# A trunk step on one core: the second FFN starts its seven-product units one tile earlier, and VectorE's work around three boundaries is reordered

## The diff under test

FFN2 begins with one plain tile instead of two, so it has one more unit. In front of it the order on ScalarE and VectorE changes: `high_gate` of the first unit goes ahead of the root of the mean squares; VectorE copies the mean squares from PSUM to `us`, forms the first unit's four weight sums while ScalarE makes the root, and `rms(3)` reads the copy on both engines; `low_sums` stands between the two hidden halves. In FFN1, `low_sums(0)` goes ahead of the hidden half of block 7. The 24 matrix steps are spread differently: before, 18 were in the third group's gate/up blocks and one behind each of the down blocks 0 to 5; now 16 are in the gate/up blocks and one is behind each of the 8 down blocks.

```diff
-        HK, PLAIN = KD // 2, {(1, 0): 4, (2, 0): 2, (1, 2): FGROUPS[2]}
+        HK, PLAIN = KD // 2, {(1, 0): 4, (2, 0): 1, (1, 2): FGROUPS[2]}
...
 # TensorE, FFN2
             dense(n0, 0, KD, xh, xl, ready=(x_lo, 24), inside=(lambda: rms(3), KD - 3))
-            for b in range(1, 4):
-                dense(n0 + b, b % 2, KD, xh, xl)
+            dense(n0 + 1, 1, KD, xh, xl)
...
 # ScalarE
             def rms(m):
                 e.wait_ge(ss, m + 1)
-                mark(e.activation(R[:], bank(4, T), ACT.Ln, bias=eps[:]), "act_own")
+                if m == 3:
+                    e.wait_ge(S("mean_ok"), 1)
+                mark(e.activation(R[:], us[:] if m == 3 else bank(4, T), ACT.Ln, bias=eps[:]), "act_own")
                 e.activation(R[:], R[:], ACT.Exp, scale=-0.5).then_inc(rt, 1)
...
-            for b in range(4):
-                i = b // 2
-                if b == 0:
-                    rms(3)
-                    tokens_high(KD - 1, base=4 * HK)
-                conv(n0 + b + 2)
-                if b == 2:
-                    high_gate(FIRST_FFN2)
-                elif b == 3:
-                    high_sums(FIRST_FFN2)
-                hidden(i, n0 + b, b % 2, groups[FFN2])
+            high_gate(FIRST_FFN2)
+            rms(3)
+            tokens_high(KD - 1, base=4 * HK)
+            high_sums(FIRST_FFN2)
+            for b in range(2):
+                hidden(0, n0 + b, b, groups[FFN2])
...
 # VectorE
+                if m == 3:
+                    e.wait_ge(ss, 4)
+                    CP(us[:], bank(4, T)).then_inc(S("mean_ok"), 1)
+                    e.wait_ge(S("mean_ok"), 1)
+                    for j in (S1, S2, S3, S4):
+                        sum_of(j, FIRST_FFN2)
                 e.wait_ge(rt, m + 1)
-                newton(R[:], bank(4, T), gs[:], "r_ready")
+                newton(R[:], us[:] if m == 3 else bank(4, T), gs[:], "r_ready")
...
             def third_group(i, n, par):
                 plain_low(i, n, par, groups[4])
-                matrix_step(3 * i + par)
-                if par:
-                    matrix_step(3 * i + 2)
+                first = 2 * i + par + (max(0, i - 2) if not par else max(0, i - 1))
+                matrix_step(first)
+                if not par and i >= 2:
+                    matrix_step(first + 1)
 
             def third_down(i, n, par):
                 normed(groups[5])(i, n, par)
-                if 2 * i + par < 6:
-                    matrix_step(18 + 2 * i + par)
+                matrix_step(16 + 2 * i + par)
...
             for n in range(8):
+                if n == 7:
+                    low_sums(0)
                 e.wait_ge(mm_done, seq(n) + 3)
                 hidden(n // 2, n, n % 2, groups[0])
...
-                elif n == 7:
-                    low_sums(0)
                 plain_low(n // 2, n, n % 2, groups[0])
...
 # VectorE, FFN2
-            for b in range(4):
-                n, i, g = n0 + b, b // 2, groups[FFN2]
+            g = groups[FFN2]
+            rms(3)
+            for b in range(2):
+                e.wait_ge(mm_done, seq(n0 + b) + 3)
+                hidden(0, n0 + b, b, g)
                 if b == 0:
-                    rms(3)
-                    conv(n + 2)
-                    tokens_low(KD - 1, base=KD)
-                e.wait_ge(mm_done, seq(n) + 3)
-                hidden(i, n, b % 2, g)
-                if b:
-                    conv(n + 2)
-                if b == 3:
                     low_sums(FIRST_FFN2)
-                plain_low(i, n, b % 2, g)
-                if b == 2:
-                    for j in (S1, S2, S3, S4):
-                        sum_of(j, FIRST_FFN2)
+            tokens_low(KD - 1, base=KD)
+            plain_low(0, n0 + 1, 1, g)
```

## The program it belongs to

```
h = x + 1/2 * SwiGLU_a(RMSNorm(x))          # FFN1
u = RMSNorm(h);  P = u @ W_in               # GLA heads and S5 groups
h = h + concat(GLA out, S5 out) @ W_out
h = h + CrossAttn(RMSNorm(h), memory K/V)
h = h + 1/2 * SwiGLU_b(RMSNorm(h))          # FFN2
y = RMSNorm_final(h)

def rms_norm(x, g): return x * rsqrt(mean(x*x) + EPS) * g
def swiglu(x, w_gu, w_down):
    g, u = split(x @ w_gu, 2);  return (silu(g) * u) @ w_down
```

## The kernel as it stood

| what | value |
|---|---|
| time, median of 3 | 1297.46 us (1296.92 to 1297.63) |
| the profiled execution's own time | 1296.79 us |
| its span in the profile | 1295.0 us |
| TensorE (PE) busy | 1270.0 us, 98%, 10275 matmuls |
| weight loads (PEld) busy | 1230.6 us, 95% |
| VectorE (DVE) busy | 861.3 us, 67% |
| ScalarE (ACT) busy | 527.3 us, 41% |
| GpSimd (POOL) busy | 350.0 us, 27% |
| share of the chain that ended last | PE 89%, DVE 6%, ACT 2%, issue 2% |

### One profiled run, no edit

How to read it: one execution, slowest core, us unless ns; L and a number is a source line. 1 busy time by engine, 2 the same in 40 slices (tenths; PEclk the granted TensorE clock), 3 DMA queues, 4 the chain that set the end, 5 groups by cost and what they waited for, 6 DMA issues and landing times.

```text
span 1295.0 us, 24300 instructions
## 1 busy us (share of the span) xinstructions
PE 1270.0 (98%) x10275; PEld 1230.6 (95%) x10275; DVE 861.3 (67%) x1056; ACT 527.3 (41%) x797; POOL 350.0 (27%) x409
## 2 busy tenths in 40 slices
PE   7999999999999999999999999999999999999997
PEld 6999999999999999999999997599999999999997
DVE  4987379844789736558565537478895589637952
ACT  6544145521223422565443224246453255414543
POOL 0025623276896202000002100032230133102321
PEclk9999999999999999999999999999999999999998
DMA  6232233263213442125423656322233323223221
GB/s 185 81 89 82 82 98 98 82 131 88 83 55 85 90 91 63 53 66 153 120 83 97 203 204 225 133 82 79 84 96 85 98 82 99 83 83 96 86 62 73
DMA packets 227148, 129.95 MB, mean 100 GB/s; under 512 B 22240, under 2 KB 221392, under 8 KB 227024
## 3 DMA queue, kind: packets, MB, share of 16 engines
q1 hardware_dynamic: 223168, 123.37, 33.4%
q10 hardware_dynamic: 3872, 5.04, 1.1%
HBM read 121.42 MB, written 5.78 MB: 98 GB/s over the span
## 4 chain that ended last, share of the span: by engine, by line
PE 89%; DVE 6%; ACT 2%; issue 2%; DMA 0%; SPq 0%; DVEq 0%; ACTq 0%
PE PS L723 86%; PE PS L1315 1%; DVE wl L1967 1%; DVE xl L2076 1%; DMA AR<-in_x_prompt 0%; PE PS L791 0%; ACT wh L1453 0%; DVE PS L2055 0%; ACT gua L1599 0%; DVE PS L2221 0%; DVE Hs L2376 0%; PE PS L1401 0%; DVE gua L2151 0%; PE PS L1293 0%; PE PS L933 0%
## 5 line engine op out<-in xcount | busy, mean ns | idle before, releaser
L1453 ACT ACTIVATE wh<-raw 128x1024 fp32r<-128x1024 f32 (+1 forms) x128 | 132.2, 1033 | 377.0 <-PE PS L723 376.9
L723 PE MATMUL PS<-yh,wh 128*128 128x288 f32 x960 | 206.1, 296 | 2.5 <-DVE yl L2164 1.6
L723 PE MATMUL PS<-yl,wh 128*128 128x288 f32 x960 | 205.0, 295 | 0.0
L723 PE MATMUL PS<-yh,wl 128*128 128x288 f32 x960 | 205.0, 295 | 0.0
L1967 DVE TENSOR_TENSOR wl<-raw,wh 128x1024 fp32r<-128x1024 f32 (+1 forms) x128 | 160.1, 1251 | 62.6 <-ACT wh L1453 61.3
L723 PE MATMUL PS<-xh,wh 128*128 128x288 f32 x768 | 171.7, 305 | 0.3 <-DVEq L2146 0.2
L723 PE MATMUL PS<-xh,ARr 128*128 128x288 f32 x768 | 169.5, 296 | 0.3
L723 PE MATMUL PS<-xh,wl 128*128 128x288 f32 x768 | 164.9, 297 | 0.0
L723 PE MATMUL PS<-xl,wh 128*128 128x288 f32 x768 | 164.8, 296 | 0.0
L723 PEld LDWEIGHTS PS<-yh,wh 128*128 128x128 f32 x960 | 154.0, 188 | 4.2 <-DVE yl L2164 1.8
L723 PEld LDWEIGHTS PS<-yh,wl 128*128 128x128 f32 x960 | 154.3, 188 | 0.0
(11 more groups left out here) (370 smaller groups left out, 2217.0 us busy)
## 6 DMA issues: line engine op xcount, KB each, us to landing
raw<-in_w_ffn_gu SPq DMA_DIRECT2D x88, 512.0 KB, 3.9
raw<-in_w_ffn_down SPq DMA_DIRECT2D x32, 512.0 KB, 4.0
raw<-in_w_in SPq DMA_DIRECT2D x16, 512.0 KB, 4.1
raw<-in_w_ckv SPq DMA_DIRECT2D x16, 512.0 KB, 3.9
raw<-in_w_ffn_down SPq DMA_DIRECT2D x16, 384.0 KB, 3.4
Hs<-in_cache_mem_k SPq DMA_DIRECT2D x6, 1024.0 KB, 7.0
raw<-in_w_out SPq DMA_DIRECT2D x8, 512.0 KB, 4.0
raw<-in_w_cq SPq DMA_DIRECT2D x8, 512.0 KB, 5.1
```

The lines of the kernel that those rows point to most:

```text
L723: return e.matmul(out, lhsT, rhs, start=start, stop=stop, **kw)
L1453: e.activation(wh[:, n % 2, 0:K * P], raw[:, n % 4, 0:K * P], ACT.Copy).then_inc(w_hi, 1)
```

## Expected

TensorE sets the end nearly everywhere, a 288-column matmul about every 131 ns, so only dropped matmuls and its waits count. The terms 3.0 - 0.3 + 0.2 give +2.9, so 1300.4 us, likely 1298.0 to 1302.2.

## Timing with the edit

The kernel needs nearly the same time, 0.31% more.

| | time, median | runs |
|---|---|---|
| before | 1297.63 us (1296.87 to 1299.55) | 7 |
| after | 1301.67 us (1300.51 to 1304.10) | 7 |

The ratio is 1.0031, 95% interval 1.0019 to 1.0042: about 4 us slower. The profiled execution after took 1301.67 us, its span is 1299.9 us against 1295.0.

What follows compares the result with a forecast made beforehand.

Steps and rivals of the forecast that it cites:

- the S5 term: Behind FFN1's last down group: TensorE waits 4.4 us for matrix step 23, less waits that end elsewhere; net +3.0 us.
- credits: Waits expected to end: 0.8 us for wl before the down group, about 0.7 of 1.0 us for Hs copies.
- the credit of 0.7 for the copies: Of TensorE's 1.0 us of waits for VectorE's Hs copies, about 0.7 goes because VectorE is then free.
- FFN1, -0.3 us: FFN1's first unit: low_sums fits idle VectorE time, but 1.4 of the 1.7 us wait returns one product later.
- FFN2, +0.2 us: In front of FFN2's first unit: 1.8 us more waiting as more work shares two blocks, against 1.6 saved.

## Review

### Why the prediction was right, with its main term at less than half its size

**The main cause, as forecast.** The change puts the last S5 matrix step behind VectorE's work for the last of eight down blocks, and TensorE's next work waits for that step. TensorE stood idle 5.15 us there, and worked at half clock afterwards. Moving the matrix steps alone took the kernel from 1295.95 to 1303.21 us (6.2 us slower by the ratio, 1.0048, interval 1.0035 to 1.0061); the whole change with the steps put back took 1295.68 us, ratio 0.9996 (0.9987 to 1.0004). The forecast was 2.9 us slower in all, the measured difference 4.0 (ratio 1.0031, interval 1.0019 to 1.0042).

**Which step was off: the S5 term, +3.0 us.** It was 4.4 us of idle time less 1.5 us of credits. From FFN1's second group of down blocks to the copies behind TensorE's S5 work, the traces before and after differ by +7.3 us. Three things were off.
- The idle time was put at 4.4 us, by VectorE's rows as they stood before; it was 5.15. Before, VectorE was free when the last down block ended; after, the step in front (2.58 us) held it, and that block's accumulate began 1.2 us after TensorE's last matmul.
- The credits came to nothing. It was said that one step fewer in front of the down group ends the 0.8 us wait for `wl`. In the changed kernel's trace 0.4 us stayed; the one step left took 4.79 us beside a GpSimd operation of 5.77 us. With the matrix steps moved alone, and with the spare matmuls below, this wait was gone. In all three the wait for `yl` grew by 0.4. The waits for VectorE's copies did go (0.7 us were counted), but slower TensorE work took their place.
- The clock was left out. With 5.15 us of idle time in front, the granted clock was 0.50, the 1.2 GHz level, and TensorE's transposes and small products with their waits took 9.34 us instead of 7.39. With 36 spare matmuls put into the wait the clock stayed at 1.00 and they took 6.76: the credit of 0.7 for the copies was about right (0.6), and the clock cost 2.6 us in this place. The whole kernel took no less with the spare matmuls (1301.93 us, ratio 1.0045), so what the clock costs in its time is not shown. The Trainium skill, "TensorE: Matmul & The Clock Gate", section "What's actually happening", says that "the default state is throttled, and activity releases the throttle"; the trace agrees, 0.50 behind the idle stretch and 1.00 where TensorE was kept busy.

**FFN1, -0.3 us.** It was said that moving low sums forward ends one wait of 1.7 us and that 1.4 returns one product later. The wait ended, and at the seventh product of that unit 1.67 us were waited where 0.57 had been, so 1.1 us returned; the stretch up to the first down block got 1.0 us shorter. Another -1.1 us was not foreseen: the first down group then ran at 6.24 us a block instead of 6.40, in all three profiled kernels with this edit and in none of the three without. Since FFN2's first down group changed its pace without an edit (below), that may be chance. In whole times the gain is not shown: with the FFN1 and FFN2 parts and the old matrix steps the ratio is 0.9996 (0.9987 to 1.0004), which leaves at most 1.7 us for both parts together.

**FFN2, +0.2 us.** It was 1.8 us more waiting less 1.6 us for 12 matmuls dropped. The size was right: that part alone took 1296.15 us against 1295.95, ratio 0.9999 (0.9991 to 1.0008). The reason was only partly right. It was said that the copy, the sums, the root and low sums no longer fit beside two blocks, and that TensorE would wait for low sums. TensorE waited 2.98 us at the unit's first product already, until bank 0 was free, and that hung on the root. Behind the wait the clock fell, to 0.61 over 4 us, which cost about 1.2 us (an estimate: 19 matmuls there instead of 30, 0.28 us of idle time left out); the forecast had no term for it. Against this stand the old waits of this place, 2.5 us, that went. So the waits grew by only 0.75 us and the clock made up most of the 1.8: that the term came out is in part luck. What held the root back is read from the rows; no run tried it alone. A VectorE operation of 0.5 us took 2.64, held up beside GpSimd's subtraction of the first unit's weights, which now runs earlier. The copy of the mean squares came after it, and ScalarE's table load of 1.28 us, which before ran while ScalarE still waited for the mean squares, came only after the copy. The Trainium skill, "SBUF — State Buffer", section "Who interferes with whom", says that a VectorE instruction with two SBUF inputs contends with a GpSimd instruction that reads SBUF; the trace agrees, the two operations end at 899.49 and 899.17.

**The sum.** The mechanism of the loss was right, but that +2.9 came this near to +4.0 is in part luck: by the traces the S5 term was too small by about 4 us and the FFN1 gain too small by almost 2. In whole times the parts don't add up to the tenth: by the ratios 6.2 for the steps and 0 for FFN2 leave -2.2 for FFN1, while the whole change with the steps put back shows -0.5 for FFN1 and FFN2 together; the intervals, about 1.5 us each way, cover that.

### What to carry to other kernels

When work is spread over the blocks of a loop, look at who waits for its last piece: behind the last block it is no longer hidden, and the waiting engine sits out all that the other engine does for that block, plus what the piece before it delays. Behind a TensorE wait look at the granted clock of what follows as well: here the work ran at 0.50 after waits of 5.15 and 4.70 us, and at 0.61 over 4 us after one of 2.98. A wait removed from one place is only gained when the next wait on the same chain doesn't end at the same time.

### What the runs showed that was not expected

The same 48 matmuls of a down block ran at 6.24 or at 6.40 us, the same over the first blocks of a group, at a granted clock of 1.00 in both. In FFN2's first down group it was 6.24 in the profile of the kernel before and 6.40 in that of the kernel with only the matrix steps moved, whose FFN2 code is the same; so 1.1 us of a group can differ without a change to it. What sets it is open.

ScalarE's table load for the root ran at 901.28 after the change, behind the copy that the activation waits for, where before it ran at 889.82, 2.9 us ahead of its activation and inside the wait. The activation now has two waits ahead of it instead of one; that this is the reason was not tried.
